# When the third lane's first expert weights are asked for, in a one-core mixture-of-experts layer

## The diff under test

SyncE issues the three first loads of lane 2 no longer before, but behind, its waits for `sgu_done` and for lane 0's gathered rows (`xg_in[0]`), together with those of lanes 3 and 4 and ahead of them. Nothing else differs.

```diff
             sp.wait_ge(hot_used, NT)
-            fetch_gate_up(0, 2)
-            fetch_down(0, 2)
             sp.wait_ge(sgu_done, NT)
             sp.wait_ge(xg_in[0], 32)
-            for u in (3, 4):
+            for u in (2, 3, 4):
                 fetch_gate_up(0, u)
                 fetch_down(0, u)
```

## The program it belongs to

```python
    _, idx = lax.top_k(jnp.where(expert_mask, sel, -jnp.inf), TOP_K)      # 8 of 64 experts for each token
    ...
    def expert_block(args):
        tok, w, e = args
        xb = h_pad[tok]
        return swiglu(xb, w_gate[e], w_up[e], w_down[e]) * w[:, None]
    ...
    shared = swiglu(ht, ws_gate, ws_up, ws_down)
```

## The kernel as it stood

| what | value |
|---|---|
| time, median of 3 (lowest, highest) | 1175.76 us (1175.7, 1176.0) |
| the profiled execution: its time, its span | 1177.3 us, 1175.5 us |
| TensorE matmul busy | 1071.4 us (91% of the span) |
| idle of TensorE before gate and up products, over the loop | 19.3 + 10.7 us, of which 12.2 and 10.7 us ended by a load of `w_up` |
| bytes over the span, mean rate | 304.83 MB, 259 GB/s |
| issue of lane 0's and lane 1's first six loads (1024 KB each) | 479.13 to 483.47 us |
| the first two gather instructions of lane 0 | 494.5 to 495.8 us |
| median time from issue to landing of a gather, 480 to 640 us | 6.2 us |

### Its profile

The page is one execution under the profiler, slowest core; times in us unless marked ns, Lnnn a source line. Parts: engine busy times, 40 slices in busy tenths (PEclk is TensorE's granted clock), DMA queues, the critical chain, the costliest instruction groups (busy, mean ns, idle before and its releaser), DMA issues.

```text
span 1175.5 us, 21255 instructions
## 1 busy us (share of the span) xinstructions
PE 1071.4 (91%) x6192; PEld 562.2 (48%) x6193; DVE 379.4 (32%) x990; ACT 259.3 (22%) x652; POOL 453.7 (39%) x500
## 2 busy tenths in 40 slices
PE   3799999998998998789999979998999999899875
PEld 3344444445775444345555535554555445455322
DVE  4211101016875225722222212222222222222365
ACT  3100010105675012012222211121122211122410
POOL 2011100005777032555555534554455545455200
PEclk9799999998999999889999999999999999999887
DMA  9931011055000511689998997999999999997295
GB/s 351 383 129 72 1 71 72 2 207 222 1 1 2 215 54 54 268 352 348 406 407 344 407 401 289 407 409 410 380 401 407 410 373 391 410 401 265 93 380 179
DMA packets 82612, 304.83 MB, mean 259 GB/s; under 512 B 16920, under 2 KB 17488, under 8 KB 65936
## 3 DMA queue, kind: packets, MB, share of 16 engines
q1 hardware_dynamic: 60272, 267.82, 58.2%
q0 software_dynamic: 17984, 33.63, 7.7%
q10 hardware_dynamic: 4320, 2.91, 0.9%
HBM read 293.76 MB, written 30.43 MB: 276 GB/s over the span
## 4 chain that ended last, share of the span: by engine, by line
PE 70%; DMA 14%; SPq 6%; DVE 4%; issue 4%; ACT 1%; POOL 1%; ACTq 0%; POOLq 0%; DVEq 0%
PE ps L1045 23%; PE ps L805 15%; PE ps L1074 11%; DMA hreg<-in_w_up 6%; PE ps L922 5%; PE ps L848 4%; DMA heap<-y_rows 3%; PE ps L871 3%; DMA heap<-in_w_mod 2%; SPq L462 2%; DMA heap<-in_w_up 2%; PE ps L1063 2%; PE ps L753 2%; PE ps L861 1%; PE ps L834 1%
## 5 line engine op out<-in xcount | busy, mean ns | idle before, releaser
L1045 PE MATMUL ps<-heap,sreg 128*64 128x256 f32 x2560 | 312.5, 387 | 19.3 <-DMA heap<-in_w_up 12.2
L1045 PEld LDWEIGHTS ps<-heap,sreg 128*64 128x64 f32 x2560 | 179.6, 138 | 148.2 <-issue 68.5
L1597 POOL DMA_INDIRECT hreg<-h_rows,take x168 | 170.0, 1012 | 59.0 <-issue 53.4
L1615 POOL DMA_INDIRECT y_rows<-freg,put x100 | 103.5, 1035 | 228.7 <-issue 222.0
L1074 PE MATMUL ps<-heap,sreg 128*64 128x512 f32 x800 | 189.9, 596 | 0.6 <-ACT sreg L683 0.6
L805 PE MATMUL ps<-heap,hreg 128*128 128x512 f32 x416 | 185.3, 601 | 2.3 <-DVE hreg L1174 2.3
L1446 DVE TENSOR_TENSOR sreg<-ps,heap 128x128 f32<-128x128 f32 x100 | 29.2, 292 | 418.8 <-ACT heap L696 418.8
L805 PEld LDWEIGHTS ps<-heap,hreg 128*128 128x128 f32 x416 | 78.5, 193 | 93.9 <-issue 92.8
L1437 DVE STREAM_TRANSPOSE sreg<-hreg 128x512 f32<-128x512 f32 x81 | 90.1, 1112 | 11.0 <-DMA hreg<-h_rows,take 7.3
L688 ACT ACTIVATE freg<-ps 128x512 f32<-128x512 f32 x100 | 59.7, 597 | 149.2 <-PE ps L1074 149.2
L1074 PEld LDWEIGHTS ps<-heap,sreg 128*64 128x64 f32 x800 | 57.5, 137 | 72.5 <-issue 58.2
(11 more groups left out here) (254 smaller groups left out, 955.9 us busy)
## 6 DMA issues: line engine op xcount, KB each, us to landing
heap<-in_w_down SPq DMA_DIRECT2D x63, 1024.0 KB, 14.8
heap<-in_w_gate SPq DMA_DIRECT2D x43, 1024.0 KB, 11.1
heap<-in_w_up SPq DMA_DIRECT2D x43, 1024.0 KB, 13.9
heap<-in_w_mod SPq DMA_DIRECT2D x12, 2048.0 KB, 12.4
hreg<-in_w_gate SPq DMA_DIRECT2D x20, 1024.0 KB
hreg<-in_w_up SPq DMA_DIRECT2D x20, 1024.0 KB
heap<-in_w_in SPq DMA_DIRECT2D x5, 2048.0 KB, 21.3
heap<-y_rows SPq DMA_DIRECT2D x5, 2048.0 KB, 10.8
```

The source lines that it names most:

```text
L1045: last = mm(pair(turnbuf(u))[64 * f:64 * f + 64], xgT[:, turnbuf(u), k], gu[:, :, k, P * f:P * f + P], start=(k == 0), stop=(k == KC - 1))
L1597: pool.indirect_dma_start(xg(u % U)[:, s * 256:s * 256 + 256], None, h2_dram.rearrange("r (q n) -> (r q) n", q=4), bass.IndirectOffsetOnAx ...
L1615: pool.indirect_dma_start(y_dram.rearrange("r (f n) -> (r f) n", f=2), bass.IndirectOffsetOnAxis(put[:, (u - 1) % U, 0:1], 0), yb[:, (u - ...
```

## On the chip

The edit hardly moved the run time (+0.37%).

| | before | after |
|---|---|---|
| median (lowest, highest), 20 runs each | 1176.88 us (1174.93, 1182.0) | 1182.42 us (1178.11, 1186.86) |
| ratio after to before, 95% interval | | 1.0037 [1.0024, 1.005] |
| profiled execution: time, span | 1177.3, 1175.5 us | 1182.77, 1180.6 us |
| TensorE matmul busy | 1071.4 us | 1071.9 us |
| idle of TensorE before gate and up products, ended by `w_up` | 12.2 + 10.7 us | 13.4 + 14.7 us |

The kernel became slower by 0.37%, about 4.4 us (0.0037 x 1176.88); the two medians lie 5.5 us (0.47%) apart, which is still inside the interval of the ratio. Single executions of either kernel scatter by 7 to 9 us, and some of that lies ahead of the change: the first expert load is issued at 479.13 us in the one profile and at 481.11 in the other.

A forecast was written before the change was run, and what follows sets the result against it. Where the change acts, TensorE waits for data and the DMA engines are full. Of 3.7 us at block 0, about 1.6 stay at block 4; with some tenths from the clock, 2 us: 1173.8 us, range 1170.5 to 1178.

The forecast's parts named there:

- Lane 0's rows land 3 to 4 us earlier without lane 2's weights beside them: Ahead of block 0: without lane 2's competing loads, lane 0's gathered rows land near 498.5 and block 0 starts near 500.
- The case that the prediction named as the strongest against it: Gather not helped, rows still at 502.2, hole 5.5 us, time 1177.5 or 1179 us; chance of any slower result 0.15.
- The hole makes the weights of lanes 2 to 4 land 2.5 us later, since gathers fill half of it: Weight queue empty from about 496 to 501; gathers (1 MB, 2.5 us at 424 GB/s) fill half, about 2.5 us lost.
- Lane 4's gate and up land near 521.5, 4 us before they are needed: Before block 4: landing near 521.5 before and 524 after, needed at 525.63 before and 522 after.
- a gain of 1.6 us at block 4: At block 4: lane 4's late gate and up let it keep only about 1.6 us of the 3.7.
- That block 3 had room: First turn: blocks 2 and 3 have room for weights that land about 2.5 us later.
- A warmer clock may add some tenths: In block 0, where the clock took part in 7.05 us for 48 products: a possible gain of some tenths.
- What is gained or lost in the first turn is not taken back: Later loads follow TensorE; 3.4 us of DMA slack between 520 and 540, so the gain should not be taken back.
- the sign of what was carried: After block 4, through the rest of the loop: a gain is carried, 2 us in sum.

## Looking back

### Why the prediction was wrong

The main cause: while SyncE waits for lane 0's gathered rows, the weight queue runs dry. Between 498 and 503 us the DMA engines moved 94 to 148 GB/s instead of about 400, and 4.1 us of transfer were lost. The later weights of the first turn slid by 4.1 to 4.9 us, and lane 4's gate and up, which had some 2 us of room, came 2.9 us after the time at which TensorE had started on them before, though TensorE was 3.6 us ahead at block 0. Behind that wait its clock was at half, which made it 4.5 us by turn 1 and 4.7 us at the end of the loop; the timed difference is 0.37%, 4.4 us. With lane 2 asked for 6.0 us later than before, but 4.5 us sooner than in the changed kernel, 0.9 us of transfer were lost, and the kernel took 1.0006 [0.9989, 1.0023] of the time before.

Step by step:

- **Lane 0's rows land 3 to 4 us earlier without lane 2's weights beside them: the mechanism held.** The wait for the rows on the chain was 3.34 us instead of 6.13, and block 0 started 3.6 us earlier after the first load (3.7 forecast). The case that the prediction named as the strongest against it, a gather that isn't helped, did not happen. The Trainium skill's page DMA: Bandwidth & Descriptors, section Queues, rings and completion order, says that each DMA engine takes turns between the queues that have work for it; the trace agrees, as the gather's wait fell from 6.13 to 3.34 us when the weight queue was nearly empty, and was 5.45 us with only lane 2's down matrix (1 MB) beside it.
- **The hole makes the weights of lanes 2 to 4 land 2.5 us later, since gathers fill half of it: mis-sized, 4.1 us of transfer and 4.8 us at the last landing; one of the two steps that failed.** GpSimd issues one gather of 128 KB each 1.30 us, which is about 100 GB/s, and the DMA engines had little else. The estimate had let 1 MB of gathers pass at 424 GB/s. In five empty microseconds they can bring half a megabyte. The last load of turn 0 (lane 4's down matrix) landed 47.0 us after the first expert load was issued before, and 51.8 us in the changed kernel; why it slid by 0.7 us more than the bytes that are missing isn't shown. This is 2.3 us of the error.
- **Lane 4's gate and up land near 521.5, 4 us before they are needed: the other step that failed.** The trace of the kernel before has no landing time for them, but it has one for the load behind them. In the changed kernel they landed 49.2 us after the first load, 2.6 us ahead of that last load; the same distance taken from its 47.0 us before gives 44.4, or 523.5 in the times of that profile, an estimate. TensorE started on them at 46.33. So the room was about 2 us, not 4. The estimate holds in other runs: with a hole made longer by the wait for lane 1's rows the last load slid by 6.6 us, which puts lane 4's gate and up at 51.0 (51.3 measured); with lane 2's down matrix loaded early the weights before them slid by 2.7 us, which puts them at 47.1 (47.4 measured). The bytes were undercounted: from 480.13 to 523.13 the engines moved 17.4 MB (14 us at 400, 15 and 14 us at 406 GB/s), so some 17.5 by 523.5, where 16.7 had been reckoned. This is 2.0 us of the error; with the 2.3 from the hole, a gain of 1.6 us at block 4 turns into a loss of 2.7, and 2.9 was measured. That block 3 had room was missed too: it waited 1.55 us for lane 3's weights, which the longer wait of block 4 hid.
- **A warmer clock may add some tenths: it went the other way, and by more.** TensorE stood idle for 3.85 us before block 4. The granted clock was 0.66 in the 5 us from 530, between its levels of 0.50 (1.2 GHz) and 1.00 (2.4 GHz), and the first 16 products took 3.46 us instead of 1.90. With lane 4's gate and up asked for 1 MB sooner the wait was 0.83 us, and they took 1.95. The Trainium skill's page TensorE: Matmul & The Clock Gate, Part 1, calls the throttled clock the default, which activity releases; the trace agrees, with a granted clock of 0.50 from 531 to 533 us, behind the idle time, and of 1.00 again from 534, with products running throughout. Block 0 and half of block 1 took 7.71 us, 0.7 more than before, so the earlier start didn't help the clock either.
- **What is gained or lost in the first turn is not taken back: right in the two profiles.** The distance from turn 1's start to the last block's transpose was 568.0 us before and 568.2 after. Only the sign of what was carried was wrong.

The test of the path: with the hole left in, but gate and up of lane 4 asked for 1 MB sooner, turn 1 started 52.48 us after the first load (52.20 before, 56.72 changed) and the time was 1.0017 [1.0, 1.0033] of before. The same exchange in the kernel before gave 1.0 [0.9985, 1.0016]. With a hole made 1.4 us longer by a wait for lane 1's rows too, turn 1 came 2.7 us later still (1.0049 [1.0035, 1.0062]). The changed kernel, timed once more, took 1.0049 [1.003, 1.0067].

What stays open: with only lane 2's down matrix loaded early, the ratio was 1.0035 [1.0017, 1.0053], while the loss of 1.1 us at turn 1 explains 0.09%. In its one profile 2.2 us more arose later in the loop, where profiles of all kernels scatter by 3.6 us. So a further price of holding lane 2 back behind the gathered rows, one that doesn't pass through lane 4's gate and up, is not excluded; no run isolates it. How much of the 4.4 us is wait and how much clock was read from the traces, not isolated by a run.

### What to carry to other kernels

A transfer that blocks the chain does get faster when the bulk loads beside it are held back, here from 6.1 to 3.3 us. But holding them back behind its landing leaves the engines with nothing for the landing, the issue and the start of the next load, and every byte later in the queue pays; first find the tightest consumer of those bytes and its room in us, from the landing times in the trace and not from a sum of planned bytes. If the bulk load is to step back, let it go on an event that comes before the queue runs empty, or shorten what lies in the queue ahead of the tightest consumer. Here the first brought the time back to that of the kernel before (1.0006) and the second nearly so (1.0017), and neither was faster than it.

### What was not expected of the hardware

- Indirect gathers of 128 KB, one issued each 1.30 us, did not fill the idle DMA engines: 94 to 148 GB/s from 498 to 503 us.
- In the changed kernel the granted clock was still 1.00 through the idle time before block 4 (526.5 to 530.3 us) and fell to half only with the first products behind it, so the price of 1.6 us was paid after the wait, in the work. In the kernel before it fell inside the idle time before block 0 (1.00 from 499 to 500 us, 0.56 in the next microsecond, 0.50 then).
- 3 MB asked for 6.0 us later, with a dip to 361 GB/s over 5 us (147 GB/s in one of them), cost nothing that could be measured: 1.0006 [0.9989, 1.0023].
